# Four convolution taps of two channel chunks moved from TensorE to GpSimd in a two-layer decoder trunk

## The diff under test

TensorE computes the last 11 taps of chunks 2 and 3 instead of 15, so 22 diagonals are made instead of 30. GpSimd makes 17 of them, then computes taps 16 to 19 of both chunks into a sum of its own (the first tap adds the bias, the others are a multiplication into a second buffer and an addition), then makes the other five. VectorE's first tap of these chunks waits for both sums and adds them where it added the bias before. The diagonals are made with a second multiplication by 1.0. The split of TensorE's taps of chunk 3 around the transposes is 6, 2 and 3 instead of 9, 2 and 4.

```diff
--- before.py
+++ after.py
@@ -35,7 +35,9 @@
 HEADS = 4
 HD = 64
 TAPS = 31
-PE_TAPS = 15
+PE_TAPS = 11
+POOL_TAPS = 4
+DVE_TAPS = TAPS - PE_TAPS - POOL_TAPS
 HH = 8
 NE = 8
 CAP = 128
@@ -126,7 +128,7 @@
 
         (diag_b, ident_b, mask_b, conv_y, sig, q_raw, sq, rs, q_t, k_t, v_n,
          p_0, p_1, w_t, conv_in, lam, smx, nmx, ssum, rsum, par_rows, dw_rows, lam_rows, lam_prod, mix_rows) = phase([
-            ("diag_b", [P, 2 * PE_TAPS - 16, P], F32), ("ident_b", [P, P], BF16), ("mask_b", [P, P], BF16),
+            ("diag_b", [P, 14, P], F32), ("ident_b", [P, P], BF16), ("mask_b", [P, P], BF16),
             ("conv_y", [P, 4, T], F32),
             ("sig", [P, 512], F32), ("q_raw", [P, 4, 512], F32), ("sq", [P, 2, 512], F32), ("rs", [P, 2, 512], F32),
             ("q_t", [P, 2, HEADS, T], F32), ("k_t", [P, HEADS, T], F32), ("v_n", [P, TT, 512], F32),
@@ -164,6 +166,9 @@
 
             return diag_a[:, n, :] if n < 16 else diag_b[:, n - 16, :]
 
+        pool_sum, pool_tap = (diag_b[:, 6 + 4 * i:10 + 4 * i, :].rearrange("p a t -> p (a t)").rearrange("p (c t) -> p c t", c=2)
+                              for i in range(2))
+
         def qk_inv_of(i):
 
             return rs[:, i, :] if i < 2 else p_0[:, i - 2, :, :].rearrange("p h t -> p (h t)")
@@ -198,7 +203,7 @@
             sem(f"n_{k}") for k in "sq eps rms rs xn xr t high low".split())
         o_part, x_add = sem("o_part"), sem("x_add")
         lam_d, lam_e, sub_g, lb_d = sem("lam_d"), sem("lam_e"), sem("sub_g"), sem("lb_d")
-        c_s, c_g, c_y, c_diag, c_pe, c_sum = (sem(k) for k in "c_s c_g c_y c_diag c_pe c_sum".split())
+        c_s, c_g, c_y, c_diag, c_pe, c_sum, c_pool = (sem(k) for k in "c_s c_g c_y c_diag c_pe c_sum c_pool".split())
         qk_raw, qk_sq, qk_ms, qk_ln, qk_rs, q_n, v_cp = (sem(k) for k in "qk_raw qk_sq qk_ms qk_ln qk_rs q_n v_cp".split())
         s_sc, s_mx, s_nm, s_ex, s_rc, s_p0, s_w = (sem(k) for k in "s_sc s_mx s_nm s_ex s_rc s_p0 s_w".split())
         a_t, a_wt, a_o, a_sq, a_ms, a_ln, a_rs, a_of, a_h, a_l = (sem(f"a_{k}") for k in "t wt o sq ms ln rs of h l".split())
@@ -369,10 +374,29 @@
                            allow_small_or_imprecise_dtypes=True))
             n_const["early"] = made[0]
             pool.wait_ge(par_cp, 2)
-            for c in range(2):
-                for k in range(PE_TAPS):
+
+            def make_diags(first, end):
+
+                for n in range(first, end):
+                    c, k = n // PE_TAPS, n % PE_TAPS
                     col = (TAPS - PE_TAPS + k) * 4 + 2 + c
-                    pool.tensor_scalar(diag(c * PE_TAPS + k), ident[:], dw[:, col:col + 1], None, ALU.mult).then_inc(c_diag, 1)
+                    pool.tensor_scalar(diag(n), ident[:], dw[:, col:col + 1], 1.0, ALU.mult, ALU.mult).then_inc(c_diag, 1)
+
+            make_diags(0, 17)
+            pool.wait_ge(c_g, 2)
+            for k in range(POOL_TAPS):
+                for c in range(2):
+                    tap, ch = DVE_TAPS + k, 2 + c
+                    w, v = dw[:, tap * 4 + ch:tap * 4 + ch + 1], conv_in[:, ch, tap:tap + T]
+                    if k == 0:
+                        pool.tensor_scalar(pool_sum[:, c, :], v, w, par[:, C_DWB + ch:C_DWB + ch + 1], ALU.mult, ALU.add).then_inc(c_pool, 1)
+                    else:
+                        if k > 1:
+                            pool.wait_ge(c_pool, 4 * k - 2 + 2 * c - 3)
+                        pool.tensor_scalar(pool_tap[:, c, :], v, w, 1.0, ALU.mult, ALU.mult).then_inc(c_pool, 1)
+                        pool.wait_ge(c_pool, 2 + 4 * (k - 1) + 2 * c + 1)
+                        pool.tensor_tensor(pool_sum[:, c, :], pool_sum[:, c, :], pool_tap[:, c, :], ALU.add).then_inc(c_pool, 1)
+            make_diags(17, 2 * PE_TAPS)
             pool.wait_ge(o_part, 1)
             step(pool.memset(span[:].bitcast(F32), 1.0))
             step(pool.memset(lmask[:], 0))
@@ -649,8 +673,13 @@
                 if first == 0:
                     dve.wait_ge(c_g, i + 1)
                     for c in (2 * i, 2 * i + 1):
-                        dve.tensor_scalar(conv_y[:, c, :], conv_in[:, c, 0:T], dw[:, c:c + 1], par[:, C_DWB + c:C_DWB + c + 1],
-                                          ALU.mult, ALU.add).then_inc(c_y, 1)
+                        if i == 0:
+                            dve.tensor_scalar(conv_y[:, c, :], conv_in[:, c, 0:T], dw[:, c:c + 1], par[:, C_DWB + c:C_DWB + c + 1],
+                                              ALU.mult, ALU.add).then_inc(c_y, 1)
+                        else:
+                            dve.wait_ge(c_pool, 4 * POOL_TAPS - 2)
+                            dve.scalar_tensor_tensor(out=conv_y[:, c, :], in0=conv_in[:, c, 0:T], scalar=dw[:, c:c + 1],
+                                                     in1=pool_sum[:, c - 2, :], op0=ALU.mult, op1=ALU.add).then_inc(c_y, 1)
                     first = 1
                 with dve.Fori(first, end) as k:
                     for c in (0, 1):
@@ -722,9 +751,9 @@
             row_max(5)
             conv_taps(1, 6, 8)
             weights(1, p_1)
-            conv_taps(1, 8, TAPS - PE_TAPS)
+            conv_taps(1, 8, DVE_TAPS)
             dve.wait_ge(c_pe, 1)
-            dve.wait_ge(c_y, 4 * TAPS - 2 * PE_TAPS)
+            dve.wait_ge(c_y, 2 * TAPS + 2 * DVE_TAPS)
             dve.tensor_tensor(conv_y[:, 2:4, :], bank[:, 0, :].rearrange("p (a t) -> p a t", a=2), conv_y[:, 2:4, :],
                               ALU.add).then_inc(c_sum, 1)
             dve.wait_ge(sub_g, 1)
@@ -1748,13 +1777,13 @@
                 return last
 
             conv_part(0, 0, PE_TAPS)
-            conv_part(1, 0, 9)
+            conv_part(1, 0, 6)
             for h in range(HEADS):
                 pe.wait_ge(s_w, 4 + h + 1)
                 pe.transpose(bank[:, 2 + h, 0:P], p_0[:, 0, h, :], ident[:])
                 pe.transpose(bank[:, 2 + h, P:2 * P], p_1[:, 0, h, 0:P], ident[:])
                 pe.transpose(bank[:, 2 + h, 2 * P:3 * P], p_1[:, 0, h, P:2 * P], ident[:]).then_inc(a_t, 1)
-            conv_part(1, 9, 11)
+            conv_part(1, 6, 8)
             pe.wait_ge(v_cp, 2)
             for b in range(2):
                 for h in (2 * b, 2 * b + 1):
@@ -1775,7 +1804,7 @@
             for b in range(2):
                 pe.wait_ge(a_sq, b + 1)
                 pe.matmul(bank[:, 4 + b, :], mean_all[:], sq[:, b, :], start=True, stop=True).then_inc(a_ms, 1)
-            conv_part(1, 11, PE_TAPS).then_inc(c_pe, 1)
+            conv_part(1, 8, PE_TAPS).then_inc(c_pe, 1)
             pe.wait_ge(c_sum, 1)
             for b in range(2):
                 pe.matmul(bank[:, 2 + b, :], mean_64[:], conv_y[:, 2 * b:2 * b + 2, :], start=True, stop=True).then_inc(g_m, 1)
```

## The program it belongs to

```python
def conformer_conv(u, dw, dw_bias, gn_gain, gn_bias):
    val, gate = jnp.split(u, 2, axis=-1)          # 512 channels each
    g = val * jax.nn.sigmoid(gate)
    y = lax.conv_general_dilated(g, dw[:, None, :], window_strides=(1,),
                                 padding=[(CONV_KERNEL - 1, 0)],    # CONV_KERNEL = 31
                                 feature_group_count=CONV_WIDTH, ...) + dw_bias
    ... # group norm over 64 channels, then silu

# layer 0
z = rms_norm(x, mix_norm[0]) @ ab_w_in[0]          # 1024 -> 2560
q, k, v, u = jnp.split(z, [512, 1024, 1536], axis=-1)
a = diff_attention(q, k, v, ...)                   # 4 heads, two softmaxes a head
c = conformer_conv(u, ...)
x = x + jnp.concatenate([a, c], axis=-1) @ ab_w_out[0]
x = x + swiglu(rms_norm(x, ffn_norm[0]), ...)
# layer 1: HGRN2 recurrence, then a top-2-of-8 expert SwiGLU
```

## The kernel as it stood

| what | value |
|---|---|
| time, median of 3 runs | 1462.72 us (1462.6 to 1465.06) |
| the profiled execution's own time | 1462.62 us |
| its span in the trace | 1460.9 us |
| PE, DVE, ACT, POOL busy | 1446.6, 1208.0, 1005.8, 148.5 us |
| granted TensorE clock, mean | 0.998 |
| chain that ended last, shares | PE 95%, ACT 2%, DVE 2%, issue 1% |
| L375, 30 diagonals on GpSimd | 17.89 to 50.97 us |
| L307, one split on VectorE, 1 MB | 2.29 us, 402 of them |
| L659, eight taps on VectorE at 47.94 us | 3.46 us |
| VectorE idle ahead of the split at 62.60 us | 0.46 us, until ACT w_h L302 |
| TensorE idle ahead of the scores at 73.21 us | 0.36 us, until DVE k_t L670 |

### One profiled run, no edit

How to read it: one execution, slowest core, us unless ns; L and a number is a source line. 1 busy time by engine, 2 the same in 40 slices (tenths; PEclk the granted TensorE clock), 3 DMA queues, 4 the chain that set the end, 5 groups by cost and what they waited for, 6 DMA issues and landing times.

```text
span 1460.9 us, 19152 instructions
## 1 busy us (share of the span) xinstructions
PE 1446.6 (99%) x7529; PEld 1224.7 (84%) x7529; DVE 1208.0 (83%) x1070; ACT 1005.8 (69%) x899; POOL 148.5 (10%) x216
## 2 busy tenths in 40 slices
PE   9999999999999999999999999999999999999998
PEld 7978888889998788888888888888888888888886
DVE  7977666666486799989988988988898898898997
ACT  6677444365547677777777777777777777777774
POOL 8305300000253002000000000000000000000200
PEclk9999999999999999999999999999999999999999
DMA  9504955546500399999999999999999999999994
GB/s 349 178 14 160 313 190 197 179 152 198 195 32 30 114 375 395 409 402 383 380 381 397 365 373 402 365 377 396 368 384 392 375 366 378 408 369 369 408 404 164
DMA packets 208499, 441.36 MB, mean 302 GB/s; under 512 B 7153, under 2 KB 56490, under 8 KB 208346
## 3 DMA queue, kind: packets, MB, share of 16 engines
q1 hardware_dynamic: 204896, 424.78, 79.0%
q0 software_dynamic: 3472, 15.38, 2.7%
q10 hardware_dynamic: 42, 0.01, 0.0%
HBM read 433.32 MB, written 10.49 MB: 304 GB/s over the span
## 4 chain that ended last, share of the span: by engine, by line
PE 95%; ACT 2%; DVE 2%; issue 1%; DMA 0%; DVEq 0%; ACTq 0%
PE bank L1558 26%; PE bank L1560 26%; PE bank L1559 26%; PE bank L1626 5%; PE bank L1629 3%; PE bank L1863 2%; PE bank L2023 2%; PE bank L1746 1%; PE bank L1844 1%; PE bank L1845 1%; DVE w_l L307 0%; PE bank L1735 0%; PE bank L1947 0%; ACT xn L1168 0%; PE bank L1614 0%
## 5 line engine op out<-in xcount | busy, mean ns | idle before, releaser
L307 DVE TENSOR_TENSOR w_l<-raw,w_h 128x2048 fp32r<-128x2048 f32 x402 | 919.8, 2291 | 161.7 <-ACT w_h L302 160.8
L302 ACT ACTIVATE w_h<-raw 128x2048 fp32r<-128x2048 f32 x402 | 771.2, 1919 | 326.7 <-PE bank L1560 258.1
L1558 PE MATMUL bank<-w_h,hs_h 128*128 128x512 f32 x892 | 353.9, 397 | 1.0 <-DVE hs_l L1033 0.6
L1560 PE MATMUL bank<-w_h,hs_l 128*128 128x512 f32 x892 | 348.2, 390 | 0.0
L1559 PE MATMUL bank<-w_l,hs_h 128*128 128x512 f32 x892 | 347.5, 390 | 0.0
L1560 PEld LDWEIGHTS bank<-w_h,hs_l 128*128 128x128 f32 x892 | 167.3, 188 | 35.9
L1558 PEld LDWEIGHTS bank<-w_h,hs_h 128*128 128x128 f32 x892 | 167.5, 188 | 35.5 <-issue 1.8
L1559 PEld LDWEIGHTS bank<-w_l,hs_h 128*128 128x128 f32 x892 | 167.8, 188 | 33.1
L1558 PE MATMUL bank<-w_h,ma_h 128*128 128x512 f32 x448 | 174.5, 389 | 0.0
L1560 PE MATMUL bank<-w_h,ma_l 128*128 128x512 f32 x448 | 174.4, 389 | 0.0
L1559 PE MATMUL bank<-w_l,ma_h 128*128 128x512 f32 x448 | 174.3, 389 | 0.0
(11 more groups left out here) (328 smaller groups left out, 1689.4 us busy)
## 6 DMA issues: line engine op xcount, KB each, us to landing
raw<-in_moe_w_in SPq DMA_DIRECT2D x224, 1024.0 KB, 7.4
raw<-in_moe_w_out SPq DMA_DIRECT2D x112, 1024.0 KB, 7.1
raw<-in_ffn_w_in SPq DMA_DIRECT2D x22, 1024.0 KB, 4.9
raw<-in_hgrn_w_in SPq DMA_DIRECT2D x16, 1024.0 KB, 5.2
raw<-in_ffn_w_out SPq DMA_DIRECT2D x11, 1024.0 KB, 4.8
raw<-in_ab_w_in SPq DMA_DIRECT2D x9, 1024.0 KB, 11.5
raw<-in_ab_w_out SPq DMA_DIRECT2D x4, 1024.0 KB, 5.3
raw<-in_hgrn_w_out SPq DMA_DIRECT2D x4, 1024.0 KB, 4.8
```

The lines of the kernel that those rows point to most:

```text
L302: act.activation(w_h[:, u0 % S, :], raw[:, u0 % R, :], ACT.Copy).then_inc(w_high, 1)
L307: eng.tensor_tensor(w_l[:, u0 % S, :], raw[:, u0 % R, :], w_h[:, u0 % S, :], ALU.subtract).then_inc(w_low, 1)
L1558: pe.matmul(o, a_high, b_high, start=start, stop=False, skip_group_check=True)
L1560: return pe.matmul(o, a_low, b_high, start=False, stop=stop, skip_group_check=True)
```

## Measured

About level: a run takes 0.37% more time than it did.

The changed kernel takes 1468.58 us (median of 7 runs, 1468.1 to 1470.69) against 1463.02 us before in the same rounds: ratio 1.0037, 95% interval 1.0027 to 1.0047, or 5.6 us slower. The first fence is the page of the changed kernel: the span, the busy time of engines, and the chain's shares by engine.

What follows compares the result with a forecast made beforehand. Bound: VectorE until the keys, then TensorE's taps, with VectorE's attention weights close behind. About 0.5 us of VectorE cost against 0.1 us gained gave +0.4 us, plus some chance of a short wait: 1463.4 us, range 1461.6 to 1467.5.

Steps and rivals of the forecast that it cites:

- TensorE's relief counts for nothing: TensorE's convolution taps: eight fewer, 3.5 us, but TensorE then waits for VectorE's attention weights, so 0.1 us of gain.
- What GpSimd's company costs VectorE: VectorE's taps before the keys: extra operand and GpSimd running alongside until 66 us, less slack, together about 0.5 us.
- an extra operand: VectorE's first tap of the last two chunks also reads GpSimd's sum, priced at 0.14 us on the chain.
- 0.46 us of slack: Slack VectorE had before the change, subtracted from the cost of GpSimd running beside its taps.
- How long GpSimd takes: GpSimd's eight multiplications and six additions after 17 diagonals: 17.5 us outside splits, sums ready near 66 us, before VectorE's 67.19.
- its way to a slower kernel: Two-operation multiplications cost GpSimd half as much again, VectorE waits some 4 us before the keys: 1467.5 us; slower 0.20.

## Looking back

### Why the prediction was wrong

The prediction said 1463.4 us, 0.7 us above the 1462.72 us known then; measured were 1468.58 us, 5.6 us slower and outside its range of 1461.6 to 1467.5. The main cause is that GpSimd's fourteen instructions for the moved taps slow VectorE's own taps beside them: VectorE is on the path at that point and delivers the keys 4.0 us late. TensorE's clock, which falls while TensorE waits for them, adds some 2.5 us. With these instructions left out of the changed kernel the ratio to before was 1.0004 (0.9994 to 1.0014), and with them alone added to the kernel before it was 1.0038 (1.0023 to 1.0052), the whole loss.

- **TensorE's relief counts for nothing: right.** The prediction took 3.5 us of matmuls off TensorE and counted 0.1 us, since VectorE's attention weights came just as late as TensorE's last taps. With the change made but GpSimd's share of the convolution left out, so with TensorE at eleven taps and GpSimd making diagonals alone, the weights came 65.17 us after the first tap, 65.16 before.
- **What GpSimd's company costs VectorE: the step that failed.** It was priced as about 0.5 us on the chain, from an extra operand (0.14 us) and from eight taps at 3.46 us beside diagonals and 3.25 us alone, less 0.46 us of slack. These terms come to 0.1 to 0.3 us for two or three groups and not to 0.5, a slip too small to matter here. Those diagonals are another load: 128 columns wide, one input. Beside multiplications and additions of 256 columns, eight taps took up to 5.98 us; a single tap took 0.47 us alone, 0.69 us beside a multiplication and 0.95 us beside an addition. All groups of taps from the first to the keys grew from 25.40 to 30.15 us, 4.75 us. The 0.46 us of slack and somewhat quicker splits left 4.0 us.
- **How long GpSimd takes: wrong, and it did not matter.** The forecast had the sums ready near 66 us, and its way to a slower kernel was a wait for them. They were ready at 52.6 us: a multiplication took 0.64 us and an addition 0.78 us, where 1.3 and 1.08 us were counted, and the two-operation form, feared as the slower one, was the quicker. GpSimd's additions took no longer than elsewhere in the kernel before (0.77 us); it was VectorE that gave way. So the figure of 1467.5 us for that way came near the measured time by luck, through another mechanism.
- **TensorE's clock: left out.** TensorE waited 4.35 us for the late keys, and its granted clock was 0.50 (1.2 GHz) for the 4.8 us after. With matmuls into an unused bank added in the wait the clock stayed at 1.00 and the weights came 2.51 us earlier; then the clock fell in the next wait, for the weights, and the next norm came only 1.3 us earlier. With both waits filled it came 3.70 us after its place in the kernel before, against 6.17 us in the changed kernel. So of 6.2 us in this stretch 3.7 are VectorE's delay and 2.5 the clock's. This split rests on the positions in the traces: the times with one wait filled (1468.63 us) and with both (1467.02 us, beside 1463.1 us of the kernel before) are not clear of the changed kernel's by their intervals.

The span grew by only 5.5 us of these 6.2. In the kernel before the granted clock was 0.83 from 490 to 500 us, in the changed kernel 1.00 from 460 to 520; whether that gives the 0.7 us back was not tested.

Single taps of the changed kernel show how VectorE loses the time (start us, us). The first three rows are VectorE's; in the others TENSOR_TENSOR is GpSimd's addition and TENSOR_SCALAR its multiplication:

```profile
43.80 0.95 DVE L688 SCALAR_TENSOR_TENSOR conv_y<-conv_in,dw,conv_y 128x256 f32<-128x256 f32 x1
44.68 0.69 DVE L688 SCALAR_TENSOR_TENSOR conv_y<-conv_in,dw,conv_y 128x256 f32<-128x256 f32 x1
45.30 0.96 DVE L688 SCALAR_TENSOR_TENSOR conv_y<-conv_in,dw,conv_y 128x256 f32<-128x256 f32 x1
```
```profile
43.69 0.78 POOL L398 TENSOR_TENSOR diag_b<-diag_b 128x256 f32<-128x256 f32 x1
44.46 0.64 POOL L396 TENSOR_SCALAR diag_b<-conv_in,dw 128x256 f32<-128x256 f32 x1
45.19 0.79 POOL L398 TENSOR_TENSOR diag_b<-diag_b 128x256 f32<-128x256 f32 x1
```

Each tap starts 0.1 to 0.2 us after a GpSimd instruction and ends 0.27 to 0.29 us after that instruction has ended. From 43.8 to 49.2 us this holds for seven taps in a row, one for each GpSimd instruction.

The page "SBUF — State Buffer" of the Trainium skill says, under "Who interferes with whom", that a VectorE instruction with two inputs in SBUF contends with a GpSimd instruction that reads SBUF, and that the order in which they are issued decides which of them blocks. The same page of the Trainium skill has, in its table "Summary: rules for kernel authors", the second one to issue blocked until the first finishes. For these taps the trace agrees: each starts second and is held until the GpSimd instruction is through. So does a split in the kernel before with GpSimd's taps added, which started 0.11 us behind an addition and took 2.83 us in place of 2.28. Two observations fit less well. GpSimd's multiplication at 48.94 us was held until 51.71 us, when a split had ended (51.45 us), though its row starts 0.23 us before the split's, at 49.17 us; so the starts in the trace do not always tell which engine is held. And beside the one-operation multiplications a tap (43.94 to 44.63 us) ended 0.17 us before the multiplication (43.73 to 44.81 us) did. It cost the tap 0.22 us all the same, as the two-operation form does, and the kernel with that form was no faster, at 1468.94 us. Which of the two engines' reads or writes collide was not separated by any run.

### What to carry to other kernels

Work moved to an idle GpSimd isn't free when VectorE is on the path beside it: here some 10.8 us of GpSimd's elementwise work (2.28 + 6 x 0.64 + 6 x 0.78, the stalls during splits left out) cost VectorE 4.3 us in the three groups beside it (0.79 + 2.52 + 0.98), in a stage where VectorE set the time of the keys. The price went by the GpSimd instruction and not by its length: 0.22 us for a tap beside a multiplication of 0.64 or of 1.09 us, 0.48 us beside an addition. Price the company from rows with the same widths and number of inputs, and ask of the engine that is slowed, not of the one that is idle, what waits for it. When a delay opens a wait on TensorE, look at the granted clock behind it: here it made 4 us into 6.

### What had not been expected of the hardware

- GpSimd's multiplication by a column of scalars took 0.64 us in the form of two operations (times the scalar, times 1.0) and 1.09 us with one operation, on 128x256 float32 beside the same VectorE taps; the diagonals of 128x128 took 0.53 and 0.84 us as medians. Before VectorE's taps began, the diagonals took as little as 0.36 and 0.60 us, so they are slowed too. The slower form of the multiplication cost VectorE as much in sum.
- VectorE's long two-input instruction (the split) held GpSimd up for 2.1 us in the changed kernel, but with GpSimd's taps added to the kernel before, one split that started 0.11 us behind a GpSimd addition took 2.83 us instead of 2.28. Beside VectorE's short two-input taps it was mostly VectorE that was held up.
- Filling one wait moved the fall of TensorE's clock to the next: with the wait for the keys filled, the granted clock was 0.51 from 94.5 to 98 us, where the changed kernel had 1.00 after its wait for the same weights.
